# Block products, down projection and output tail of a hybrid decoder step: weight sums one unit ahead, f split at the front, two fused tail instructions

## The chip, the cores and the metric

One Trainium2 chip, one of its cores. The metric is the time of one execution of the whole program in device microseconds; the time shown is the median of three executions.

## The reference, cut to what matters

The program computes one layer of a decoder for 16 learned tokens and 512 prompt tokens in one sequence and 8 sequences of 8 new tokens (592 tokens, width 2048). After the mixer (retention and sliding-window attention) and its output projection, each token passes a gated feed-forward network of hidden width 5632 and a layer norm; the first 16 tokens are dropped from the result. The part that the change touches is:

```python
h = layer_norm(ALPHA * x + mixed @ w_out, ln_mix_g, ln_mix_b)
f = (jax.nn.silu(h @ w_ffn_gate) * (h @ w_ffn_up)) @ w_ffn_down
return layer_norm(ALPHA * h + f, ln_ffn_g, ln_ffn_b)
# layer_norm: (x - mean) * rsqrt(var + LN_EPS) * g + b, over the 2048 columns of a token
```

## The kernel before

All matrix products run on TensorE in a 32-bit format with fewer bits than the full one (fp32r). To keep precision, each operand is split into a high part (a cast, done by ScalarE) and a low part (the operand less the high part, done by VectorE), and each product is the sum of three: high by high, high by low, low by high. So TensorE's work is prepared tile by tile by ScalarE, then VectorE, and semaphores hand it on. In the last stages 576 tokens are left, in two halves of 288 columns.

**Block products (gate and up).** w_ffn_gate and w_ffn_up are worked off in 44 units, alternately gate (par 0) and up (par 1): a unit is 256 hidden columns by all 2048 inputs, seen as a 2 by 2 block matrix and multiplied in a scheme of 7 products instead of 8 (`product`, L997, j = 0 to 6). A product is 24 matmuls of 128x288 (8 rows of tiles, three terms each). Four weight sums per unit are needed (`weight_sum`, L1836): n = 0 makes t1, n = 1 overwrites a block of the raw weights, n = 2 makes t2 from t1, n = 3 updates t2. Products 1, 2, 3 and 4 read them. ScalarE casts the operand of product j (`weight_hi`, L1343), VectorE takes the low part (`weight_lo`, L1848), into a ring of three slots, so they run about one product ahead of TensorE. The raw weights of a unit (`unit_raw[par]`, L293) are loaded by SyncE (L559) when all seven low parts of the unit before the last one are done.

A product adds into a PSUM bank that an earlier one opened: product 2 goes on in bank 0 after product 0 has been copied out to cg or cu by ScalarE (`keep_part`, L1354, counted by part_kept). VectorE's `block` (L1856) then adds the other banks to the kept parts in four steps, during the first steps of the next unit; TensorE's product 6 waits for the first of them. After the up unit, `f_make` (L1875) multiplies cg by cu, and only then may the next gate unit's part be kept in cg (ScalarE waits for f_ready). f goes to device memory from GpSimd's queue, two row tiles of 128 at a time.

The order of all this is written out by hand: VectorE's `unit` (L1881) makes at step j the sums (n = 0 and 1 before the low part of product 1, n = 2 before that of product 2, n = 3 before that of product 3), then `weight_lo`, then the block steps of the unit before (`after_gate`, `after_up`, L1930 to 1939). Units 0 and 1 are written apart; the other 42 run in a loop of 7 laps of 3 pairs, on every engine.

**Down projection.** f comes back in 11 groups of 512 rows (f_raw, loaded by GpSimd's queue, L2213). A group is 4 iterations of 4 pieces of 24 matmuls, 16 pieces in all (`down`, L627). Piece by piece ScalarE casts the weights (`hi_d`), VectorE adds TensorE's result to yb (`add`) and takes the low part of the weights (`lo_d`). The f of the next group is split into fh and fl meanwhile, one of its 4 row blocks per iteration, at the end of the iteration (L1444 on ScalarE, `f_rest`, L1966, on VectorE). TensorE waits at the start of a group for all 4 row blocks (f_lo, L1031).

**Tail.** yb is turned back to token rows in 5 tiles of up to 128 tokens by 2048. VectorE makes mean and variance per tile, ScalarE the root, VectorE the reciprocal and a scaled mean; ScalarE normalises (L1475), VectorE multiplies by g (L2027), and the addition of b is shared: columns 1344 and up on VectorE (L2029), the rest on GpSimd (L2246). SyncE stores a tile when both are done.

Of the kernel before, what the change touches and what calls it, by code (L numbers as in the profile page):

```python
# [65 lines left out]
POOL_ROWS = 6  # L66
POOL_COLS = 1344
CACHE_SLOTS = 3
# [87 lines left out]
def hymba_step_kernel(nc, I, O):  # L156
# [10 lines left out]
    with ExitStack() as ctx:  # L167
# [307 lines left out]
        y_dev = sem("y_dev")  # L475
        y_scale = sem("y_scale")
        y_normed = sem("y_normed")
        y_gained = sem("y_gained")
        y_biased_a = sem("y_biased_a")
        y_biased_b = sem("y_biased_b")  # L480
        y_out = sem("y_out")
# [53 lines left out]
        def _(sp_):  # L535
# [62 lines left out]
            for tt, (t0, n) in enumerate(TT):  # L598
                sp_.wait_ge(y_biased_a, tt + 1)
                sp_.wait_ge(y_biased_b, tt + 1)  # L600
                dst = O["y_s"].rearrange("b t d -> (b t) d") if tt == 4 else O["y_p"][0, t0:t0 + n, :]
                sp_.dma_start(dst, yo[0:n, tt, :]).then_inc(y_out, 16)
# [466 lines left out]
        def _(act):  # L1069
# [357 lines left out]
            def hi_d(b, q):  # L1427
                hi(b, q, to=wh_d, of=raw_d)
# [10 lines left out]
            def downs(b0, f_count, gs, q_free):  # L1439

                with act.Fori(0, DN) as r:
                    for q in range(SLOTS):
                        hi_d(r + (b0 + 1), q)
                    act.wait_ge(f_in[gs], f_count)  # L1444
                    act.wait_ge(piece_used, q_free)
                    act.copy(fh[gs][:, bass.ds(r, 1), :], f_raw[gs][:, bass.ds(r, 1), :]).then_inc(f_hi, 1)

            act.wait_ge(product_done, UNITS * PROD)
# [21 lines left out]
            for tt, (t0, n) in enumerate(TT):  # L1470
                act.wait_ge(y_var, tt + 1)
                act.activation(small[0:n, 80 + tt:81 + tt], small[0:n, 90 + tt:91 + tt], ACT.Sqrt).then_inc(y_dev, 1)
            for tt, (t0, n) in enumerate(TT):
                act.wait_ge(y_scale, tt + 1)
                act.activation(yo[0:n, tt, :], yo[0:n, tt, :], ACT.Identity, bias=small[0:n, 110 + tt:111 + tt],  # L1475
                               scale=small[0:n, 80 + tt:81 + tt]).then_inc(y_normed, 1)


        @block.vector
        def _(dve):  # L1480
# [399 lines left out]

            def unit(u, par, slots, sets, before):  # L1881

                for j in range(PROD):
                    if j == 1:
                        weight_sum(u, par, 0, sets)
                        weight_sum(u, par, 1)
                    elif j == 2:
                        weight_sum(u, par, 2)
                    elif j == 3:
                        weight_sum(u, par, 3)  # L1890
                    weight_lo(u, par, j, slots[j])
                    before(j)
# [47 lines left out]

            unit(1, 1, [ring_slot(PROD + j) for j in range(PROD)], 32, after_gate(0))
            with dve.Fori(0, LAPS) as i:
                for n in range(LAP):
                    m = i * LAP + (n + 1)
                    for par in range(2):
                        v = 2 * (n + 1) + par
                        u = lap_unit(i, n, par)
                        unit(u, par, [(v * PROD + j) % RING for j in range(PROD)], m * 32 + 32,
                             after_gate(u - 1) if par else after_up(u - 1, m - 1))

# [25 lines left out]

            for r in range(DN):
                dve.wait_ge(h_in[r % 2], 16 * (r // 2 + 1))
# [5 lines left out]
                f_rest(1, r, KP + r + 1)  # L1984
# [34 lines left out]
            for tt, (t0, n) in enumerate(TT):  # L2019
                dve.wait_ge(y_dev, tt + 1)  # L2020
                c.link(dve.reciprocal(small[0:n, 80 + tt:81 + tt], small[0:n, 80 + tt:81 + tt]))
                dve.scalar_tensor_tensor(out=small[0:n, 110 + tt:111 + tt], in0=small[0:n, 100 + 2 * tt:101 + 2 * tt], scalar=-1.0,
                                         in1=small[0:n, 80 + tt:81 + tt], op0=ALU.mult, op1=ALU.mult).then_inc(y_scale, 1)
            dve.wait_ge(gain_in, 32)
            for tt, (t0, n) in enumerate(TT):
                dve.wait_ge(y_normed, tt + 1)
                dve.tensor_tensor(yo[0:n, tt, :], yo[0:n, tt, :], g_row[0:n, :], ALU.mult).then_inc(y_gained, 1)  # L2027
                dve.wait_ge(y_gained, tt + 1)
                dve.tensor_tensor(yo[0:n, tt, POOL_COLS:], yo[0:n, tt, POOL_COLS:], b_row[0:n, POOL_COLS:], ALU.add)\  # L2029
                    .then_inc(y_biased_a, 1)  # L2030


        @block.gpsimd
        def _(pool):
# [207 lines left out]
            for row, name in ((g_row, "ln_ffn_g"), (b_row, "ln_ffn_b")):  # L2242
                pool.dma_start(row[:, :], I[name].to_broadcast([P, D])).then_inc(gain_in, 16)
            for tt, (t0, n) in enumerate(TT):
                pool.wait_ge(y_gained, tt + 1)
                pool.tensor_tensor(yo[0:n, tt, 0:POOL_COLS], yo[0:n, tt, 0:POOL_COLS], b_row[0:n, 0:POOL_COLS], ALU.add)\  # L2246
                    .then_inc(y_biased_b, 1)
            pool.wait_ge(kv_out, 16 * (2 + 2 * DEC_B + 2))
# [24 lines left out]
```

## Time and profile before

| what | value |
|---|---|
| median of the runs (lowest, highest) | 2845.28 us (2844.78, 2846.93) |
| the profiled execution | 2837.38 us, its span 2835.8 us |
| TensorE matmul busy | 2592.2 us, 91% of the span |
| VectorE, ScalarE, GpSimd busy | 1527.0, 889.8, 343.5 us (54%, 31%, 12%) |
| chain of work that ended last | PE 78%, DVE 11%, ACT 5%, issue 4%, POOL 1% |
| mean granted clock of TensorE | 0.968 of full speed |
| block products | about 1078 to 2190 us of the span |
| down projection | about 2190 to 2792 us |
| tail | about 2792 us to the end |

The span runs from the first to the last instruction. PE is TensorE, PEld its weight loads, DVE VectorE, ACT ScalarE, POOL GpSimd, SP SyncE. An instruction is named by its line in the kernel; a wait is put down to the instruction that ended it last. Busy matmuls overlap: one of 128x288 is shown 0.29 us long, and they start 0.13 us apart. The chain follows the work back from the last instruction, at each step to what released it.

### The profile page before, as it was taken

Reading aid. Unit: us, or ns where it says so; the run is one execution under the profiler, and the core shown is the slowest. Engines: PE = TensorE matmul, PEld = TensorE weight load, DVE = VectorE, ACT = ScalarE, POOL = GpSimd, SP = SyncE. Lnnn points to the kernel's source line nnn. Section 1 sums busy time; section 2 is a strip of 40 time slices with the busy share of each in tenths; the row PEclk is TensorE's granted clock in tenths of the full one; section 3 lists DMA queues with packets and bytes.
Section 4 is the critical chain, followed back from the end, with each engine's and each line's share of the span. In section 5 each row is a group of like instructions: output and inputs, shape, how many; then the busy total and the mean of one; then the engine's idle time right before and its main releaser. Section 6 shows DMA issues by size and latency. Waiting matters only on the chain.

```text
span 2835.8 us, 48502 instructions
## 1 busy us (share of the span) xinstructions
PE 2592.2 (91%) x18737; PEld 2495.3 (88%) x18737; DVE 1527.0 (54%) x2176; ACT 889.8 (31%) x1445; POOL 343.5 (12%) x330
## 2 busy tenths in 40 slices
PE   6999999999999973999999898989899999999994
PEld 5989898988889963998999898989899999999994
DVE  6334343435665456665656565666666444444446
ACT  4223232224432233333333333333334222222223
POOL 4102121113330560000000000000000000000002
PEclk9999999999999986999999999999999999999997
DMA  5223232331222221233332232332334433333331
GB/s 159 85 83 106 84 104 88 101 99 53 64 58 77 74 94 61 98 106 98 98 107 98 89 108 86 98 107 98 107 98 145 147 95 109 92 98 94 91 106 69
DMA packets 326520, 271.85 MB, mean 96 GB/s; under 512 B 11472, under 2 KB 310944, under 8 KB 324912
## 3 DMA queue, kind: packets, MB, share of 16 engines
q1 hardware_dynamic: 309904, 208.70, 24.1%
q0 software_dynamic: 15760, 55.76, 5.7%
q10 hardware_dynamic: 688, 4.85, 0.5%
q8 instruction: 143, 2.34, 0.4%
q14 instruction: 25, 0.20, 0.0%
HBM read 236.69 MB, written 33.03 MB: 95 GB/s over the span
## 4 chain that ended last, share of the span: by engine, by line
PE 78%; DVE 11%; ACT 5%; issue 4%; POOL 1%; DMA 0%; DVEq 0%; ACTq 0%; POOLq 0%
PE G L634 20%; PE G L622 17%; PE G L1017 15%; PE A L1017 13%; PE G L648 7%; ACT uh L1352 3%; DVE t L1846 2%; PE A L754 1%; DVE unit_raw L1846 1%; ACT lg L1216 1%; DVE cu L1879 1%; PE A L712 1%; DVE yo L2027 1%; PE A L708 1%; PE A L741 1%
## 5 line engine op out<-in xcount | busy, mean ns | idle before, releaser
L1017 PE MATMUL G<-oph,uh 128*128 128x288 f32 x1232 | 379.7, 308 | 125.6 <-DVE ul L1854 64.2
L634 PE MATMUL G<-fh,wh_d 128*128 128x288 f32 x1408 | 421.0, 299 | 26.7 <-DVE fl L1969 26.7
L634 PE MATMUL G<-fl,wh_d 128*128 128x288 f32 x1408 | 419.3, 298 | 0.0
L634 PE MATMUL G<-fh,wl_d 128*128 128x288 f32 x1408 | 416.6, 296 | 0.0
L1486 DVE TENSOR_TENSOR wl<-raw,wh 128x512 fp32r<-128x512 f32 x200 | 164.0, 823 | 419.7 <-ACT wh L1077 419.4
L1017 PE MATMUL G<-opl,uh 128*128 128x288 f32 x1232 | 372.8, 303 | 0.0
L1017 PE MATMUL G<-oph,ul 128*128 128x288 f32 x1232 | 371.4, 301 | 0.0
L1017 PE MATMUL A<-oph,uh 128*128 128x288 f32 x1232 | 366.7, 298 | 0.0
L1017 PE MATMUL A<-opl,uh 128*128 128x288 f32 x1232 | 363.5, 295 | 0.0
L1017 PE MATMUL A<-oph,ul 128*128 128x288 f32 x1232 | 362.2, 294 | 0.0
L1017 PEld LDWEIGHTS G<-oph,uh 128*128 128x128 f32 x1232 | 240.5, 195 | 134.8 <-DVE ul L1854 70.5
L1854 DVE TENSOR_TENSOR ul<-unit_raw,uh 128x1024 fp32r<-128x1024 f32 x176 | 215.7, 1226 | 251.9 <-ACT uh L1352 251.5
L622 PE MATMUL G<-xh,wh 128*128 128x288 f32 (+1 forms) x1344 | 305.4, 308 | 6.0 <-issue 4.6
L634 PEld LDWEIGHTS G<-fh,wh_d 128*128 128x128 f32 x1408 | 268.1, 190 | 29.0 <-issue 26.5
L622 PE MATMUL G<-xl,wh 128*128 128x288 f32 (+1 forms) x1344 | 291.1, 298 | 0.0
L622 PE MATMUL G<-xh,wl 128*128 128x288 f32 (+1 forms) x1344 | 290.2, 297 | 0.0
L1077 ACT CAST wh<-raw 128x512 fp32r<-128x512 f32 x232 | 143.5, 620 | 460.3 <-PE G L622 331.5
L1975 DVE TENSOR_TENSOR yb<-yb,G 128x576 f32 (+1 forms) x160 | 120.8, 755 | 301.6 <-PE G L634 301.6
L1352 ACT CAST uh<-unit_raw 128x1024 fp32r<-128x1024 f32 x176 | 184.8, 1050 | 278.9 <-DVE unit_raw L1846 189.6
L634 PEld LDWEIGHTS G<-fl,wh_d 128*128 128x128 f32 x1408 | 269.3, 191 | 0.0
L634 PEld LDWEIGHTS G<-fh,wl_d 128*128 128x128 f32 x1408 | 268.4, 191 | 0.0
L1077 ACT CAST wh_d<-raw_d 128x512 fp32r<-128x512 f32 x176 | 109.4, 623 | 456.5 <-PE G L634 456.5
(275 smaller groups left out, 4806.3 us busy)
## 6 DMA issues: line engine op xcount, KB each, us to landing
unit_raw<-in_w_ffn_gate SPq DMA_DIRECT2D x44, 1024.0 KB, 6.4
unit_raw<-in_w_ffn_up SPq DMA_DIRECT2D x44, 1024.0 KB, 6.4
raw_d<-in_w_ffn_down SPq DMA_DIRECT2D x176, 256.0 KB, 2.7
raw<-in_w_in SPq DMA_DIRECT2D x168, 256.0 KB, 2.9
raw<-in_w_out SPq DMA_DIRECT2D x64, 256.0 KB, 2.7
f_dram<-cu POOLq DMA_DIRECT2D x22, 576.0 KB, 4.1
f_raw<-f_dram POOLq DMA_DIRECT2D x11, 1152.0 KB, 6.6
states<-in_state_ret POOLq DMA_DIRECT2D x32, 256.0 KB, 4.7
```

Source lines behind the costliest of these rows:

```text
L622: mm = pe.matmul(G[:, par, n, 0:nt], w[:, q, k, :], x[:, kk, t0 + n * nt:t0 + (n + 1) * nt], start=one, stop=(kk == KT - 1 and w is wl))
L634: mm = pe.matmul(G[:, q % 2, n, 0:NL], w[:, q, k, :], x[gs][:, k, n * NL:(n + 1) * NL], start=one, stop=(k == KP - 1 and w is wl_d))
L648: mm = pe.matmul(G[:, q // 2, n, 0:NL], w[:, q, k, :], x[:, kk, M0 + n * NL:M0 + (n + 1) * NL], start=one, stop=(q % 2 == 1 and k == KP - ...
L708: pe.matmul(A[0:n, 2, 0:DK], q_rot[:, k, t0:t0 + n], state[:, k, :], start=(k == 0), stop=False)
L712: mm = pe.matmul(A[:, 3, k * DK:(k + 1) * DK], kd[0:n, c % 2, k * P:(k + 1) * P], vt[0:n, c % 2, :], start=True, stop=True)
L1017: mm = pe.matmul(out, w[slot][:, k, :], x[:, k, :], start=(one and k == 0 and n == 0), stop=(k == HK - 1 and n == 2), skip_group_check=True)
L1077: act.copy(to[:, q], of[:, q]).then_inc(piece_hi, 1)
L1352: act.copy(uh[slot][:, :, :], src).then_inc(unit_hi, 1)
L1486: dve.tensor_tensor(to[:, q], of[:, q], f32(high[:, q]), ALU.subtract).then_inc(piece_lo, 1)
L1846: dve.tensor_tensor(out, x, y, ALU.add).then_inc(w_sum, 1)
L1854: dve.tensor_tensor(ul[slot][:, :, :], src, f32(uh[slot][:, :, :]), ALU.subtract).then_inc(unit_lo, 1)
L1975: return dve.tensor_tensor(y, y, gl(q % 2), ALU.add)
```

## The change

- Weight sums: in step j of a unit VectorE first takes the low part of product j; at j = 2 it then makes the unit's own sum 3, at j = 5 the sums 0 and 1 of the next unit, at j = 6 its sum 2; then the block steps as before. Sum 0 waits for the next unit's raw weights and for the low part of product 4 (t1 is free), sum 3 for the low part of product 2 (t2 is free). The sums of unit 1 are made within the written-out unit 0. The last of VectorE's 7 laps is written out behind a loop of 6, since its last unit has no next one.
- Down: on ScalarE and VectorE the split of a row block of the next f stands at the front of an iteration instead of its end.
- Tail: per tile VectorE makes mean and variance, then (y - mean) * g in one instruction, the reciprocal, then y * scale + b in one instruction. ScalarE's normalisation, the scaled mean and GpSimd's additions are gone.

```diff
@@ ScalarE, down
                 with act.Fori(0, DN) as r:
-                    for q in range(SLOTS):
-                        hi_d(r + (b0 + 1), q)
                     act.wait_ge(f_in[gs], f_count)
                     act.wait_ge(piece_used, q_free)
                     act.copy(fh[gs][:, bass.ds(r, 1), :], f_raw[gs][:, bass.ds(r, 1), :]).then_inc(f_hi, 1)
+                    for q in range(SLOTS):
+                        hi_d(r + (b0 + 1), q)
@@ VectorE, weight_sum
                 if n == 0:
                     dve.wait_ge(unit_in[par], sets)
-                elif n in (2, 3):
-                    dve.wait_ge(w_sum, u * 4 + (0, 0, 1, 3)[n])
+                    if not isinstance(u, int) or u > 0:
+                        dve.wait_ge(unit_lo, u * PROD - 2)
+                elif n == 2:
+                    dve.wait_ge(w_sum, u * 4 + 1)
+                elif n == 3:
+                    dve.wait_ge(w_sum, u * 4 + 3)
+                    dve.wait_ge(unit_lo, u * PROD + 3)
@@ VectorE, unit
-            def unit(u, par, slots, sets, before):
+            def unit(u, par, slots, before, next_sets):
                 for j in range(PROD):
-                    if j == 1:
-                        weight_sum(u, par, 0, sets)
-                        weight_sum(u, par, 1)
-                    elif j == 2:
-                        weight_sum(u, par, 2)
-                    elif j == 3:
+                    weight_lo(u, par, j, slots[j])
+                    if j == 2:
                         weight_sum(u, par, 3)
-                    weight_lo(u, par, j, slots[j])
+                    elif j == 5 and next_sets is not None:
+                        weight_sum(u + 1, 1 - par, 0, next_sets)
+                        weight_sum(u + 1, 1 - par, 1)
+                    elif j == 6 and next_sets is not None:
+                        weight_sum(u + 1, 1 - par, 2)
                     before(j)
@@ VectorE, unit 0 written out
             weight_lo(0, 0, 5, 0)
+            weight_sum(1, 1, 0, 32)
+            weight_sum(1, 1, 1)
             weight_lo(0, 0, 6, 0)
+            weight_sum(1, 1, 2)
...
-            with dve.Fori(0, LAPS) as i:
+            def lap(i, last=False):
...
+            with dve.Fori(0, LAPS - 1) as i:
+                lap(i)
+            lap(LAPS - 1, last=True)
@@ VectorE, down (the first group likewise)
                     b = r + b0
+                    f_rest(gs, r, r + (f_count + 1))
                     for q in range(SLOTS):
                         add(b, q, bass.ds(r * 4 + q, 1)).then_inc(g_free[q % 2], 1)
                         lo_d(b + 1, q)
-                    f_rest(gs, r, r + (f_count + 1))
@@ VectorE, tail, for each tile behind its mean and variance
-            for tt, (t0, n) in enumerate(TT):
+                if tt == 0:
+                    dve.wait_ge(gain_in, 32)
+                dve.scalar_tensor_tensor(out=yo[0:n, tt, :], in0=yo[0:n, tt, :], scalar=small[0:n, 100 + 2 * tt:101 + 2 * tt],
+                                         in1=g_row[0:n, :], op0=ALU.subtract, op1=ALU.mult).then_inc(y_gained, 1)
                 dve.wait_ge(y_dev, tt + 1)
                 c.link(dve.reciprocal(small[0:n, 80 + tt:81 + tt], small[0:n, 80 + tt:81 + tt]))
...
                 dve.wait_ge(y_gained, tt + 1)
-                dve.tensor_tensor(yo[0:n, tt, POOL_COLS:], yo[0:n, tt, POOL_COLS:], b_row[0:n, POOL_COLS:], ALU.add)\
-                    .then_inc(y_biased_a, 1)
+                dve.scalar_tensor_tensor(out=yo[0:n, tt, :], in0=yo[0:n, tt, :], scalar=small[0:n, 80 + tt:81 + tt],
+                                         in1=b_row[0:n, :], op0=ALU.mult, op1=ALU.add).then_inc(y_done, 1)
```

## Rows read from the trace of the kernel before

**Rows 1.** Waits of the whole span: who, for whom, us in total, times, longest.

```profile
PEld G L1017 <- ACT cg L1359: 21.5, 15, 1.4
PE G L634 <- DVE fl L1969: 26.7, 10, 2.8
```

**Rows 2.** Loop branches by line: duration in ns, least, median, most.

```profile
L1024 PEldq COMPARE_BRANCH  x7: 76/5582/5861, 1306.7 to 2187.7; - x7
L1039 PEldq COMPARE_BRANCH  x4: 76/208/208, 2347.2 to 2674.9; - x4
L1942 DVEq COMPARE_BRANCH  x7: 50/56/56, 1300.6 to 2181.7; - x7
```

**Rows 3.** Timeline of VectorE in the tail: start us, us, what, idle before.

```profile
2797.17 0.15 DVE L2017 TENSOR_SCALAR small<-small 128x1 f32<-128x1 f32 x1
...
2801.24 2.29 DVE L2027 TENSOR_TENSOR yo<-yo,g_row 128x2048 f32<-128x2048 f32 x1 [1.18 <-ACT yo L1475]
...
2822.23 5.10 DVE L2027 TENSOR_TENSOR yo<-yo,g_row 64x2048 f32<-64x2048 f32 x1
```

**Rows 4.** Timeline of GpSimd in the tail, its last instruction of work.

```profile
2827.41 3.71 POOL L2246 TENSOR_TENSOR yo<-yo,b_row 64x1344 f32<-64x1344 f32 x1 [2.22 <-DVE yo L2027]
```

**Rows 5.** Timeline of VectorE around the start of a gate unit, 1250 to 1276.

```profile
1254.03 1.23 DVE L1854 TENSOR_TENSOR ul<-unit_raw,uh 128x1024 fp32r<-128x1024 f32 x1 [1.53 <-ACT uh L1352]
1257.53 1.23 DVE L1854 TENSOR_TENSOR ul<-unit_raw,uh 128x1024 fp32r<-128x1024 f32 x1 [2.27 <-ACT uh L1352]
...
1266.71 1.23 DVE L1854 TENSOR_TENSOR ul<-t,uh 128x1024 fp32r<-128x1024 f32 x1 [1.12 <-ACT uh L1352]
1267.85 0.45 DVE L1872 TENSOR_TENSOR cu<-cu,A 128x288 f32<-128x288 f32 x1
1268.33 1.36 DVE L1879 TENSOR_TENSOR cu<-cg,cu 128x1152 f32<-128x1152 f32 x1
1269.61 1.22 DVE L1846 TENSOR_TENSOR t<-t,unit_raw 128x1024 f32<-128x1024 f32 x1
...
1275.11 1.23 DVE L1854 TENSOR_TENSOR ul<-unit_raw,uh 128x1024 fp32r<-128x1024 f32 x1 [0.80 <-ACT uh L1352]
```

**Rows 6.** Timeline of ScalarE in the same gate unit.

```profile
1265.63 1.05 ACT L1352 CAST uh<-t 128x1024 fp32r<-128x1024 f32 x1 [2.79 <-DVE t L1846]
1269.78 0.40 ACT L1359 COPY cg<-G 128x288 f32<-128x288 f32 x1 [3.10 <-DVE cu L1879]
```

**Rows 7.** Timeline of TensorE: products 0, 1 (its last matmul) and 2 there.

```profile
1262.47 0.30 PE L1017 MATMUL G<-oph,uh 128*128 128x288 f32 x1
...
1268.74 0.29 PE L1017 MATMUL G<-oph,ul 128*128 128x288 f32 x1
1270.23 0.40 PE L1017 MATMUL G<-oph,uh 128*128 128x288 f32 x1 [1.20 <-ACT cg L1359]
```

**Rows 8.** Loads of raw weights (L563), all 88: us from issue to landing.

```profile
DMA to landing us min/median/max: 5.1/6.4/9.6
```

**Rows 9.** Timeline of VectorE in the second unit's first step (two low parts).

```profile
1138.60 2.47 DVE L1854 TENSOR_TENSOR ul<-unit_raw,uh 128x1024 fp32r<-128x1024 f32 x2 [6.16 <-ACT uh L1352]
```

**Rows 10.** Stretches, down: length, busy, clock, DMA; nine full groups summed; one iteration.

```profile
sum 489.41, PE 465.39 PEld 463.31 DVE 219.95 ACT 110.48 POOL 6.86; mean PE 51.71 PEld 51.48 DVE 24.44 ACT 12.28 POOL 0.76
...
2190.11:2243.43 53.32, 50.68 (x385) 50.45 (x384) 27.56 (x40) 12.27 (x20) 3.22 (x5) 1.00 0.52 163
2732.84:2785.00 52.16, 52.16 (x391) 52.12 (x391) 24.72 (x37) 13.35 (x24) 0.00 (x0) 0.97 0.25 84
2364.85:2377.51 12.66, 12.66 (x98) 12.66 (x97) 6.11 (x9) 3.07 (x5) 0.00 (x0) 1.00 0.29 83
```

**Rows 11.** Timeline of all engines at the start of a down group.

```profile
2350.80 0.76 DVE L1969 TENSOR_TENSOR fl<-f_raw,fh  x1
...
2352.08 0.40 PE L634 MATMUL G<-fh,wh_d 128*128 128x288 f32 x1 [2.73 <-DVE fl L1969]
```

**Rows 12.** Instructions of L1592 (a scalar per partition, one input in PSUM): duration in ns.

```profile
L1592 DVE SCALAR_TENSOR_TENSOR states<-states,hcs,A x32: 739/743/743, 182.4 to 622.2; 128x512 f32<-128x512 f32 x32
```

More of the change, by code:

```diff
@@ L66 @@
 POOL_ROWS = 6
-POOL_COLS = 1344
 CACHE_SLOTS = 3
@@ L475, in hymba_step_kernel @@
         y_dev = sem("y_dev")
-        y_scale = sem("y_scale")
-        y_normed = sem("y_normed")
         y_gained = sem("y_gained")
-        y_biased_a = sem("y_biased_a")
-        y_biased_b = sem("y_biased_b")
+        y_done = sem("y_done")
         y_out = sem("y_out")
@@ L598, in _ @@
             for tt, (t0, n) in enumerate(TT):
-                sp_.wait_ge(y_biased_a, tt + 1)
-                sp_.wait_ge(y_biased_b, tt + 1)
+                sp_.wait_ge(y_done, tt + 1)
                 dst = O["y_s"].rearrange("b t d -> (b t) d") if tt == 4 else O["y_p"][0, t0:t0 + n, :]
@@ L1472, in _ @@
                 act.activation(small[0:n, 80 + tt:81 + tt], small[0:n, 90 + tt:91 + tt], ACT.Sqrt).then_inc(y_dev, 1)
-            for tt, (t0, n) in enumerate(TT):
-                act.wait_ge(y_scale, tt + 1)
-                act.activation(yo[0:n, tt, :], yo[0:n, tt, :], ACT.Identity, bias=small[0:n, 110 + tt:111 + tt],
-                               scale=small[0:n, 80 + tt:81 + tt]).then_inc(y_normed, 1)
         @block.vector
@@ L1939, in after_up @@
                 return at_step
-            unit(1, 1, [ring_slot(PROD + j) for j in range(PROD)], 32, after_gate(0))
-            with dve.Fori(0, LAPS) as i:
+            unit(1, 1, [ring_slot(PROD + j) for j in range(PROD)], after_gate(0), 2 * 32)
+            def lap(i, last=False):
                 for n in range(LAP):
@@ L1947, in _ @@
                         u = lap_unit(i, n, par)
-                        unit(u, par, [(v * PROD + j) % RING for j in range(PROD)], m * 32 + 32,
-                             after_gate(u - 1) if par else after_up(u - 1, m - 1))
+                        unit(u, par, [(v * PROD + j) % RING for j in range(PROD)],
+                             after_gate(u - 1) if par else after_up(u - 1, m - 1),
+                             None if last and n == LAP - 1 and par else m * 32 + (32 + 32 * par))
+            with dve.Fori(0, LAPS - 1) as i:
+                lap(i)
+            lap(LAPS - 1, last=True)
             def lo_d(b, q):
@@ L1977, in _ @@
             for r in range(DN):
+                f_rest(1, r, KP + r + 1)
                 dve.wait_ge(h_in[r % 2], 16 * (r // 2 + 1))
@@ L1983, in _ @@
                     lo_d(B_FFN + r + 1, q)
-                f_rest(1, r, KP + r + 1)
             def downs(b0, gs, f_count):
@@ L2018, in _ @@
                                   ALU.add).then_inc(y_var, 1)
-            for tt, (t0, n) in enumerate(TT):
+                if tt == 0:
+                    dve.wait_ge(gain_in, 32)
+                dve.scalar_tensor_tensor(out=yo[0:n, tt, :], in0=yo[0:n, tt, :], scalar=small[0:n, 100 + 2 * tt:101 + 2 * tt],
+                                         in1=g_row[0:n, :], op0=ALU.subtract, op1=ALU.mult).then_inc(y_gained, 1)
                 dve.wait_ge(y_dev, tt + 1)
                 c.link(dve.reciprocal(small[0:n, 80 + tt:81 + tt], small[0:n, 80 + tt:81 + tt]))
[L2022 to L2027, printed above, removed]
                 dve.wait_ge(y_gained, tt + 1)
-                dve.tensor_tensor(yo[0:n, tt, POOL_COLS:], yo[0:n, tt, POOL_COLS:], b_row[0:n, POOL_COLS:], ALU.add)\
-                    .then_inc(y_biased_a, 1)
+                dve.scalar_tensor_tensor(out=yo[0:n, tt, :], in0=yo[0:n, tt, :], scalar=small[0:n, 80 + tt:81 + tt],
+                                         in1=b_row[0:n, :], op0=ALU.mult, op1=ALU.add).then_inc(y_done, 1)
         @block.gpsimd
@@ L2243, in _ @@
                 pool.dma_start(row[:, :], I[name].to_broadcast([P, D])).then_inc(gain_in, 16)
[L2244 to L2247, printed above, removed]
             pool.wait_ge(kv_out, 16 * (2 + 2 * DEC_B + 2))
```

## The prediction

> **What bounds the kernel now.** I read the chain of waits first: by the table above TensorE holds 78% of it, VectorE 11%, ScalarE 5%. Any gain must therefore be TensorE standing still, or work behind its last matmul. The list of waits names two repeated stalls that belong to the parts changed here: 15 of 1.43 us in the block products (21.5 us on the weight-load side), until ScalarE has copied cg out of G, and 10 of about 2.7 us in the down stage (26.7 us), until VectorE has written fl [rows 1]. A third stall, at the edge of the three-pair loop, is TensorE's own branch of 5.6 us [rows 2]; nothing in the change touches it. Behind the last matmul stands the tail, bound by VectorE and GpSimd taking turns [rows 3, 4].
>
> **Part 1, weight sums one unit ahead.** In the gate unit that starts at 1262.47, product 2 may not start until cg is kept, cg not until f is made (L1879), f not until product 6 of the up unit is in (L1872). VectorE reaches L1872 only at 1267.85, since two sums stand ahead of the split of product 1 and a third ahead of that of product 2, with ScalarE's cast between each pair. Product 1's last matmul starts at 1268.74, product 2's first at 1270.23; 0.13 of that is a matmul's spacing, so 1.36 is lost [rows 5 to 7].
> With the first three sums made before, the cast for product 2 waits only for product 6. A matmul is 0.29 long at 0.13 spacing, so that product's end is seen some 0.16 to 0.18 after 1262.47, and the cast starts at 1262.65. The split follows a cast's start by 1.08 (1265.63 to 1266.71) and takes 1.23: done at 1264.96. The fourth sum now waits for that split's own end (0.04 like the gap before L1879): 1265.00. L1872 follows 1.14 later at 1266.14, L1879 0.48 later at 1266.62 (before: 1268.33, so 1.7 earlier), cg's copy 1.45 after it at 1268.07, the weight load of product 2 another 0.45 later at 1268.52. The weight load of an unstalled product would start with the last matmul before it, 1268.74. So the stall goes entirely, with only 0.2 us to spare. I take the 21.5 us [rows 1], bounded by 15 x 1.36 = 20.4 and, with the slow second matmul after a stall, 22. If the chain is 0.5 longer than I add up, 15 x 0.3 = 4.5 of it stays; I allow 0.5 for that.
> What moves with it: three sums per unit, 3.42 us of VectorE (1.22 each, 1.14 apart), now sit before the splits of product 6 and of the next unit's product 0. There VectorE idled 1.53 and 2.27 us, 3.80 together, for ScalarE [rows 5]. So 0.38 is left and the split of product 0 (behind it the block sum for which TensorE's product 6 waits) keeps its time. The split of product 6 slips by 0.75 and the next weight load with it; that load has about 20 us until it is read and lands in 5.1 to 9.6 [rows 8]. A load issued later is nearer to TensorE's loop edge, where code is fetched too: 0 to 0.5 us on each of 6 edges, 0.5 taken in all.
> In the first two units there is no such room: the third sum falls between the splits of product 6 and of unit 1's product 0, which ran in one piece from 1138.60, and pushes back by 1.14 the block sum behind them, for which TensorE stands; the 6.16 us that VectorE idled before take only the other two [rows 9]: +1.0, bounds 0 and 1.2.
> VectorE's lap loop loses one of 7 laps to straight code and gains two waits a unit. Its branch costs 0.05 us now [rows 2]; I count nothing.
>
> **Part 2, f split at the front.** In steady state nothing moves on ScalarE or VectorE: the split that closed row block r's iteration now opens that of r+1, the same place, but handles the rows one iteration earlier. So fl for a group is complete some 12.7 us before TensorE wants it. An iteration without a wait takes 12.66, a group 50.64. Nine groups from stall to stall took 489.41 [rows 10], 33.6 more than 9 x 50.64: that is stalls and stretches behind them in which the granted clock is at 1.2 instead of 2.4 GHz. The first group, at 1.00 throughout, has 2.7 over (53.32); the stretch behind the last stall, at a mean of 0.97 over 52.16 us, lost 0.03 of it, 1.6. Sum 37.8. Without the wait TensorE does not stop, so I take the half-clock stretches as gone too; 26.7 [rows 1] is the low bound without them.
> What is late next? The waits for wl_d and for G are kept four pieces ahead by work that does not move. Between fl's end (2351.56) and TensorE's start (2352.08) lies another 0.5 us, its sequencer's loop entry [rows 11]; inside a group the same work at each iteration's edge costs nothing (12.66 is 96 matmuls at 0.132 [rows 10]), so I take 0, bound 10 x 0.5 = 5. The loop's outer edge, until now under the stall, branched in 0.08 to 0.21 us, all four times [rows 2].
> The Trainium skill ("Runtime: NRT & Kernel Launch", section on instruction fetch mechanics) says that a taken branch to code outside a small window of pages stops the engine for a fetch, and prefetch only runs straight on. By that rule the loop edge laid bare here could cost what the lap edge does, which would be the code-fetch rival below; the trace's branch times speak against it for this loop and for it only at the lap edge. f's loads start one iteration earlier, on GpSimd's queue where nothing else stands behind them; nothing waits for them.
>
> **Part 3, the tail.** Before, a tile costs VectorE one multiply and a short add; the multiply takes 2.29 us alone and 5.10 beside GpSimd's share of the add (2801.24 and 2822.23) [rows 3]. GpSimd's last add ends at 2831.12 [rows 4]. After, GpSimd has none, and a tile is two fused instructions of 128x2048 on VectorE. No such one is in the trace; with two tensors and a scalar of its own 128x512 take 0.743 [rows 12], and 1152 against 288 columns cost 1.36 against 0.45 [rows 5], 1.05 ns a column: 0.743 + 1536 x 1.05 = 2.36 from above, 2.29 (the plain multiply, equal in columns) from below; I take 2.29 as the nearest in size. Start to start that is 2.2, twice, and I allow 0.56 for the three small instructions of a tile and the waits between them (one takes 0.15, [rows 3]): 4.96 a tile. The first starts at 2797.24, behind the instruction at 2797.17; the fifth ends at 2797.24 + 4 x 4.96 + 4.67 = 2821.75. That is 9.4 earlier (bounds 8.7 and 9.6), and the last store behind it is the same. ScalarE's five normalisations vanish; they were hidden behind VectorE but for the first (2.1 us, inside the 9.4).
>
> **Sum** against the profiled execution (2837.38, span 2835.8): -21.5 - 37.8 - 9.4 + 1.0 + 0.5 + 0.5 = -66.7. The median of the runs shown, 2845.28, lies 7.9 above the profiled one; I put the same difference on it: 2778.6, say 2779.
>
> **Rivals.**
> A. The gate stall only shrinks. For it: the spare 0.2 us, and a chain of five hand-overs. Against: each comes from a row. At half the stall left 2779 + 10 = 2789.
> B. The clock falls in the down stage all the same. For: a mean of 0.97 behind a stall. Against: the first group, which no stall opens, shows 1.00 [rows 10]. 37.8 - 26.7 = 11 comes back: 2790.
> C. Code fetch at a laid-bare loop edge, TensorE's outer down loop or VectorE's grown lap loop. Against: [rows 2]. Four or five edges at 5.6: 2779 + 25 = 2804.
> D. Parts of the change do not do what they say (the tail's fused instructions run like the 5.10 us ones, 10 x 2.8 = 28): 2807. Against: GpSimd is idle there, and 0.743 is no slower than other work of that size.
> E. The other sign. The moved sums wait for a weight load one unit earlier than the splits did; if it is late, VectorE stands with the split of product 6, that of the next product 0 and the block sum queued behind, and TensorE's product 6 waits in each of 42 units. The 0.38 us of room decides; the gain is eaten at 66.7 / 42 = 1.6 us a unit, and at 2 us the time is 2779 + 84 = 2863. For: the room is small. Against: the load issued at about 1255.3 is read at 1276.3 [rows 5] and takes at most 9.6 [rows 8].
> F. More than forecast: short waits of TensorE in the block products that my sum leaves alone shrink too, since ScalarE and VectorE are less late. One matmul's spacing, 0.13, in each of 42 units is 5.5: 2773.
>
> **How the numbers follow.** Forecast 0.68, A 0.11, B 0.05, C 0.04, D 0.03, E 0.02, F 0.07. The forecast's own range is 2774 (upper bounds of the gains, no cost at the start) to 2788 (loop entry 5, chain 4). Taking in F, A and B gives 2771 to 2796, with C, D, E and their mixtures left out. A difference of 0.2%, 5.7 us, is about what a measurement of this kernel can tell from none: faster by more 0.96, within 0.01, slower 0.03.
>
> **What would show it.** Right: no wait of TensorE on cg or fl in the list of waits, but still six of about 7 us at the lap edge; pairs inside a lap 1.4 us shorter; groups of the down stage at 50.6 us and clock 1.00; L2027's successors at 2.29 us, and about 5.0 us for a tile of the tail instead of the 6 now. Wrong: a wait on the new product 2 or product 6, VectorE's splits standing on ScalarE less than before with TensorE late, a branch of some us at L1039, or fused instructions well above 2.36.

## Result and profile after

The changed kernel takes 2769.26 us (median of 4 runs, 2766.51 to 2770.78), the kernel before 2845.57 (4 runs, 2844.78 to 2846.93): ratio 0.973, 95% interval 0.9713 to 0.9747, or -76.3 us. I had forecast 2779, from 2771 to 2796. The direction and every part came as argued; the time lies 1.7 us under the range.

The profiled execution of the changed kernel took 2770.78 us, span 2768.9. Against the profiled execution of before (2837.38, span 2835.8) that is -66.6; the sum of the prediction was -66.7. So the part-by-part working met the profile, almost to the digit by some luck (the tail gave 0.6 us less than its term, the other two parts 0.4 more), and what failed is the one step behind it, from the profile to the median of the runs.

The stages in the two timelines, from the start of a matmul to the start of another. Block products: first to last. Down: from its first matmul to the last one ahead of the first turning of yb (at 2753.3 us before), since from there on the rest of the last group and the turning of yb alternate. The third row is all that is behind that matmul, the tail with it; the start of the block products moved by 0.4 us.

| us | before | after | difference | forecast |
|---|---|---|---|---|
| block products | 1111.58 | 1091.74 | -19.8 | -19.5 (-21.5 + 1.0 + 0.5 + 0.5) |
| down | 563.39 | 525.54 | -37.9 | -37.8 |
| behind that matmul, to the end | 82.5 | 73.6 | -8.8 | -9.4 |

The list of waits after, of TensorE (PE) and its weight loads (PEld): us in total, times, longest.

```profile
PEld G L1012 <- DVE ul L1849: 71.5, 7, 33.6
...
PEld G L1012 <- issue: 41.5, 6, 7.6
PE G L1012 <- issue: 40.1, 6, 7.4
...
PE G L1012 <- DVE cg L1859: 5.1, 1, 5.1
```

No line of TensorE waiting for cg from ScalarE and none for fl is left: both stalls of [rows 1] are gone, 15 and 10 of them. The six lap edges stay. The last line is product 6 of unit 0 at the start, 4.1 us before and 5.1 now: the +1.0 of the prediction.

What a gate stall was worth is read from the first lap, which has three of them and no lap edge: TensorE alone from its first to its last matmul, before and after.

```profile
1169.53:1308.84 139.31, 135.77 (x1010) 1.00 0.32 104
```

```profile
1169.69:1304.68 134.99, 134.99 (x1009) 1.00 0.32 107
```

That is 4.32 us for three stalls, 1.44 each, 21.6 for all 15; TensorE does not stop in the lap any more.

The stretches of the down stage after (length, busy time of each engine, granted clock, DMA share, GB/s): the whole stage, and nine full groups.

```profile
2169.72:2695.26 525.54, 525.54 (x3985) 525.54 (x3984) 254.81 (x374) 126.14 (x205) 10.05 (x14) 1.00 0.37 113
2220.26:2676.14 455.88, 455.88 (x3458) 455.88 (x3457) 220.36 (x324) 110.72 (x180) 5.24 (x7) 1.00 0.34 101
```

Nine groups take 455.88, that is 50.65 each, against 489.41 in [rows 10]; TensorE is busy in all of it at clock 1.00. The 0.5 us of loop entry [rows 11], which I took as hidden, is hidden, and the outer edge branches as before:

```profile
L1034 PEldq COMPARE_BRANCH  x4: 76/208/208, 2319.7 to 2623.7; - x4
L1019 PEldq COMPARE_BRANCH  x7: 83/5460/6203, 1302.5 to 2167.4; - x7
L1951 DVEq COMPARE_BRANCH  x6: 50/56/56, 1296.6 to 2017.8; - x6
```

The tail after, VectorE's timeline, first tile and last instruction; the ones between repeat it:

```profile
2739.10 0.15 DVE L2021 TENSOR_SCALAR small<-small 128x1 f32<-128x1 f32 x1
2739.17 2.34 DVE L2025 SCALAR_TENSOR_TENSOR yo<-yo,small,g_row 128x2048 f32<-128x2048 f32 x1
2741.43 0.16 DVE L2028 RECIPROCAL small<-small 128x1 f32<-128x1 f32 x1
2741.62 2.35 DVE L2030 SCALAR_TENSOR_TENSOR yo<-yo,small,b_row 128x2048 f32<-128x2048 f32 x1
2743.89 0.26 DVE L2020 BATCH_NORM_AGGREGATE small<-ostats 128x2 f32<-128x24 f32 x1
...
2744.26 2.34 DVE L2025 SCALAR_TENSOR_TENSOR yo<-yo,small,g_row 128x2048 f32<-128x2048 f32 x1
...
2761.93 2.34 DVE L2030 SCALAR_TENSOR_TENSOR yo<-yo,small,b_row 64x2048 f32<-64x2048 f32 x1
```

A fused instruction takes 2.34 or 2.35, a tile 5.09 from start to start (2739.17 to 2744.26), where I had 2.29 and 4.96. The work behind the small instruction of [rows 3] ends 25.2 us after it, before 34.0 (the end of GpSimd's add in [rows 4]): -8.8.

### The profile page after: what moved, and what is told of

Its sections match the earlier page's. It is cut to its first block, busy times and chain, and to the rows that moved or that the text cites. A ratio compares the mean times of both kernels' runs of the same rounds, so it can differ in the third digit from the quotient of the medians.

```text
span 2768.9 us, 48550 instructions
## 1 busy us (share of the span) xinstructions
PE 2576.9 (93%) x18737; PEld 2486.2 (90%) x18737; DVE 1522.2 (55%) x2171; ACT 884.2 (32%) x1440; POOL 324.5 (12%) x325
## 3 DMA queue, kind: packets, MB, share of 16 engines
q8 instruction: 143, 2.34, 0.3%
## 4 chain that ended last, share of the span: by engine, by line
PE 88%; DVE 7%; ACT 3%; issue 2%; POOL 1%; DMA 0%; DVEq 0%; ACTq 0%; POOLq 0%
PE G L629 20%; PE G L1012 18%; PE A L1012 18%; PE G L617 18%; PE G L643 7%; PE A L749 1%; ACT lg L1211 1%; PE A L707 1%; DVE ul L1849 1%; PE A L703 1%; PE A L736 1%; ACT uh L1347 0%; POOL xl L2043 0%; DVE yo L2030 0%; PE A L799 0%
## 5 line engine op out<-in xcount | busy, mean ns | idle before, releaser
L1849 DVE TENSOR_TENSOR ul<-t,uh 128x1024 fp32r<-128x1024 f32 x132 | 160.5, 1225 | 215.8 <-ACT uh L1347 215.8
L617 PEld LDWEIGHTS G<-xh,wh 128*128 128x128 f32 x1344 | 215.9, 189 | 30.8 <-issue 27.7
```

What stands on the lines that cost most here:

```text
L617: mm = pe.matmul(G[:, par, n, 0:nt], w[:, q, k, :], x[:, kk, t0 + n * nt:t0 + (n + 1) * nt], start=one, stop=(kk == KT - 1 and w is wl))
L1849: dve.tensor_tensor(ul[slot][:, :, :], src, f32(uh[slot][:, :, :]), ALU.subtract).then_inc(unit_lo, 1)
```

## Experiments

The question is why the runs of before lie 8 us above its profile and those of after do not. Four theories are named in the first expectation.

**e0: the kernel before, unchanged.**

> The kernel before, unchanged, profiled a second time. Open: its timed runs (2844.8 to 2846.9 us) lie some 8 us above its one profiled execution (2837.4 us, span 2835.8); the changed kernel has no such difference. Theory H (half clock behind the stalls of the down stage differs from execution to execution): this profile has a span other than 2835.8, by about 1.6 us for each stall more or fewer behind which the granted clock shows 1.2 GHz; FFN products (first to last matmul, 1111.6 us) and the tail (82.5 us) stay within 1 us, and only the down stage (563.4 us) differs. With a half-clock stretch behind all ten stalls the down stage would be near 570 and the time 2844. Theory T (the difference sits in the tail, where VectorE and GpSimd share rows): the tail is longer than 82.5 us, the down stage 563.4. Theory G (the gate stalls): the FFN products are longer than 1111.6. Theory P (the profile itself makes an execution 8 us shorter): span 2835.8 again, all stages as before, timed runs 2845 again.

Measured: 2845.32 us against 2845.39, ratio 0.9997 (0.9988 to 1.0006). Its profiled run took 2839.19 us, span 2837.6. The eleven runs reach from 2837.03 to 2848.14. The second profile beside the first one; TensorE alone from the start of unit 0 to the start of its product 6, the last one, and in the rest of the block products, first of before and then of e0:

```profile
1078.23:1141.58 63.35, 27.89 (x145) 0.74 0.11 34
...
1141.58:2189.82 1048.24, 990.94 (x7248) 0.98 0.31 103
```

```profile
1076.72:1143.46 66.74, 31.36 (x145) 0.68 0.10 32
...
1143.46:2191.64 1048.18, 990.64 (x7248) 0.98 0.31 103
```

Unit 0 is 3.4 us longer at a lower mean clock; the rest is equal, and the unit starts 1.5 us sooner. The down stage is 563.38, as in the first profile, so what theory H asked of this profile, a down stage of another length, did not come; nor did the equal span of theory P. The block products are longer, as theory G would have it, but not in the gate stalls; this profile does not decide between the theories.

The runs themselves do more. Of before and e0 together 44 executions are listed with span and mean granted clock. The four at 0.967 or 0.968 have spans of 2835.4 to 2838.1 us, the thirteen at 0.965 2842.0 to 2844.6, the seven at 0.963 2845.0 to 2848.3. The thirteen at 0.966 lie between (2838.4 to 2843.9), with some overlap: the executions in which TensorE was granted less of its clock are the slower ones, though this does not say in which stage. The profile of [rows 10] was at 0.968, one of the shortest.

**e1, e2, e3: one part of the change alone.** e1 has the weight sums one unit ahead, e2 the f split at the front, e3 the new tail; each is that part of the diff shown above.

> The kernel before with part 1 alone (weight sums one unit ahead). By the profiles the FFN products fall from 1111.6 to 1091.7 us, so -19.8 us in the profiled span. Theories H and T: timed against before also -19.8, 2825.7 us, and its timed runs still lie some 8 us above a profile like the first one. Theory G (the extra belongs to the gate stalls): -28 to -30, about 2816 us. Theory P (constant offset of timed runs): -19.8.

> The kernel before with part 2 alone (f split at the front of an iteration). By the profiles the down stage falls from 563.4 to 525.5 us, -37.9. Theory H: timed against before -46 to -48, about 2798 us, its timed runs within 2 us of its own profile. Theories T, G and P: -37.9, about 2807.6 us, its timed runs still about 8 us above what its profile gives.

> The kernel before with part 3 alone (tail in two fused VectorE instructions a tile). By the profiles the stretch from the last weight-by-f matmul to the end falls from 82.5 to 73.6 us, -8.8. Theories H and G: timed against before -8.8, about 2836.7 us. Theory T: -17 to -19, about 2828 us. Theory P: -8.8, unless the offset goes with the old tail's stores.

| alone | us, median | ratio, 95% | difference | by the profiles |
|---|---|---|---|---|
| e1 sums | 2824.37 | 0.9932 (0.9918 to 0.9945) | -21.0 | -19.8 |
| e2 split | 2800.31 | 0.9841 (0.9827 to 0.9854) | -45.1 | -37.9 |
| e3 tail | 2834.30 | 0.9959 (0.9945 to 0.9972) | -11.1 | -8.8 |

The three differences add up to -77.2, the whole change to -76.3, so nothing shows that the parts touch each other, within intervals of 4 us to either side. The interval of e2 (-49 to -41 us) leaves out -37.9; those of e1 (-23 to -16) and e3 (-16 to -8) hold what the profiles say and leave out theories G (-28) and T (-17). e2's median is also the time of its own profiled run (2800.06), as theory H asked and P did not; e3, which keeps the down stalls, lies 6.3 us above its own (2828.01). So the extra belongs to the down stalls. e1 still has those ten stalls, and its profile caught the case that the profile of before had missed. The 5 us behind each of the ten stalls, TensorE alone: length, busy time, granted clock, DMA share, GB/s. First the kernel before:

```profile
2243.43:2248.43 5.00, 5.00 (x38) 1.00 0.86 275
2297.10:2302.10 5.00, 5.00 (x28) 0.71 0.87 274
2352.07:2357.07 5.00, 4.99 (x38) 1.00 0.88 287
2405.78:2410.78 5.00, 4.99 (x26) 0.66 0.87 287
2461.01:2466.01 5.00, 5.00 (x28) 0.72 0.84 275
2515.94:2520.94 5.00, 5.00 (x38) 1.00 0.84 273
2569.61:2574.61 5.00, 5.00 (x26) 0.66 0.85 275
2624.82:2629.82 5.00, 5.00 (x28) 0.71 0.86 275
2679.64:2684.64 5.00, 4.99 (x38) 1.00 0.19 56
2732.85:2737.85 5.00, 5.00 (x26) 0.66 1.00 404
```

And e1, three of its ten, which all lie between 0.50 and 0.69:

```profile
2221.44:2226.44 5.00, 5.00 (x27) 0.66 0.87 273
...
2331.76:2336.76 5.00, 5.00 (x27) 0.68 0.87 281
2386.87:2391.87 5.00, 5.00 (x21) 0.50 0.89 281
```

The stalls are equally long in both (2.9 to 3.1 us from one matmul to the next, the last 2.6). In before four of them are followed by full clock, 38 matmuls in 5 us, and six by a stretch at 1.2 GHz, 26 to 28 matmuls; in e1 all ten are (in e0's profile six, in e3's seven). The whole down stage of e1 then takes 572.44 instead of 563.39, at a mean clock of 0.96:

```profile
2167.86:2740.30 572.44, 545.82 (x3985) 0.96 0.34 104
```

That is 9.1 us, and 2837.4 + 9.1 = 2846.4 is where the runs of before lie (2845.4). The time of e1's profiled run, 2824.36, is its median.

**e6: the stalls stay, the idleness goes.** Before, with dummy matmuls in the ten down stalls:

```
+ def warm():
+     for _ in range(18):
+         pe.matmul(A[:, 0, 0:NL], ops_hl[5][0][:, 0, 0:P], ops_hl[4][0][:, 0, :], start=True, stop=True)
  def downs(g, gs):
+     warm()
      wait_apart(pe, f_lo, g * KP + KP)
```

and the same ahead of the two last waits for f_lo; ahead of the first batch TensorE also waits for the last block sum, so that the bank of A is free.

> The kernel before, and in each of its ten stalls of the down stage TensorE first runs 18 matmuls of 128x288 on old data into a free bank of A (2.4 us at full clock, about 3 us the stall), and only then waits for fl. The work that the reference asks for is unchanged. Theory H (half the clock behind the stalls is what differs from execution to execution): the waits stay and the groups still start 3 us late, but no stretch at 1.2 GHz follows: the down stage, 563.4 us in two profiles of before and 572.4 in that of e1, comes to 554.5 (563.4 - 8.9), with or without luck, and the timed runs fall by 7 + 9 = 16 us, to about 2829, lying within 3 us of the profile. Rival (the slow matmuls behind a stall are a cost of restarting the pipeline after the wait and come whatever TensorE did before): down stage 563 to 572 as before, time 2845.

Measured: 2833.02 us (2828.89 to 2834.87) against 2845.14, ratio 0.9955 (0.9941 to 0.9968), -12.1. The down stage of its profile:

```profile
2190.44:2745.42 554.98, 551.92 (x4165) 549.73 (x4164) 254.45 (x374) 125.65 (x205) 10.07 (x14) 1.00 0.35 107
```

554.98 at clock 1.00, where 554.5 was expected: each group still starts 3.0 us late, but behind none of the ten stalls does the clock fall. The rival, a restart cost that comes whatever TensorE did before, is out. In the runs the gain is 12 and not 16, with 16 inside the interval (9 to 17): runs at 2829 and runs at 2833 to 2835, about as far apart as the two lengths of unit 0 in e0, which e6 leaves alone (its profile, at 2829.48, has the short one). The profiles of before and e6 differ by 8.4 us in the down stage, so of the 7.9 us between the runs and the profile of before e6 accounts for 3.7 (0.7 to 8.4), where e2 accounts for 7.2 (3.6 to 11.3).

**e12: the changed kernel, unchanged, a second profile.**

> The changed kernel, unchanged, profiled a second time. Reading so far: an execution of the kernel before differs from the next by two things, how many of the ten stalls of the down stage are followed by 1.2 GHz (down stage 563.4 to 572.4 us) and whether the matmuls after the second and third product of unit 0 run at 1.2 GHz (the products from unit 0 to the start of its product 6's stall take 59.0 or 62.4 us, in all profiles so far one or the other). The changed kernel has only the second and the length of the six lap edges left: down stage 525.54 again, the stretch of unit 0 59.0 or 62.4, timed runs 2764 to 2772. If the down stage differs from 525.5, the reading is wrong.

Measured: 2770.71 us (2766.89 to 2773.85). The down stage is 525.54 again, the stretch of unit 0 58.9, and the profiled run (2772.10) again lies a little above the median and not below it. The highest run is 2 us above what I had expected; the block products were 1089.41 instead of 1091.74, and TensorE reached them 3.7 us later (1081.58 instead of 1077.85), so the stages before them vary by some us as well.

**e11: how much room part 1 had.** The changed kernel with the third sum of a unit back ahead of the split of product 2:

```
  for j in range(PROD):
+     if j == 2:
+         weight_sum(u, par, 2)
      weight_lo(u, par, j, slots[j])
...
-     elif j == 6 and next_sets is not None:
-         weight_sum(u + 1, 1 - par, 2)
```

and unit 1's third sum is taken out of unit 0.

> The changed kernel with the third weight sum of a unit back where it was, ahead of the split of product 2; the first two stay one unit ahead. By the prediction's chain cg's copy had 0.2 us to spare before TensorE's product 2; the sum takes 1.14 of VectorE. If the chain is right: 15 stalls of 0.9 to 1.1 us come back in the gate units, 14 to 17 us, and the start of unit 1 gets its 1.0 us back: +13 to +16, about 2783 us. Rival (the chain has more room than added up): fewer or shorter stalls, under +8. Rival (two sums ahead are enough because ScalarE's cast comes first): -1, 2768.

Measured: 2774.41 us (2773.03 to 2778.06) beside 2770.71 of e12 on the same chip, +4 with an uncertainty of about as much, so the trace has to say what it is. My +13 to +16 was wrong, by the way the sum's 1.14 was charged; the time is the one of the first rival, but the reason is not that the chain had more room. TensorE at the start of a gate unit's product 2, e11:

```profile
1411.58 0.29 PE L1012 MATMUL G<-oph,ul 128*128 128x288 f32 x1
1412.05 0.40 PE L1012 MATMUL G<-oph,uh 128*128 128x288 f32 x1 [0.17 <-ACT cg L1354]
1412.29 0.30 PE L1012 MATMUL G<-opl,uh 128*128 128x288 f32 x1
```

The first matmul comes 0.34 late (0.47 instead of 0.13) and the second 0.11, 0.44 in all, 15 times. VectorE from the split of product 1 on, first in the changed kernel and then in e11:

```profile
1402.16 1.23 DVE L1849 TENSOR_TENSOR ul<-unit_raw,uh 128x1024 fp32r<-128x1024 f32 x1 [1.03 <-ACT uh L1347]
1403.30 0.45 DVE L1864 SCALAR_TENSOR_TENSOR cu<-cu,A 128x288 f32<-128x288 f32 x1
1405.47 1.23 DVE L1849 TENSOR_TENSOR ul<-t,uh 128x1024 fp32r<-128x1024 f32 x1 [1.72 <-ACT uh L1347]
```

```profile
1403.36 1.22 DVE L1849 TENSOR_TENSOR ul<-unit_raw,uh 128x1024 fp32r<-128x1024 f32 x1 [1.03 <-ACT uh L1347]
1404.50 0.45 DVE L1864 SCALAR_TENSOR_TENSOR cu<-cu,A 128x288 f32<-128x288 f32 x1
1404.86 1.22 DVE L1841 TENSOR_TENSOR t<-t,unit_raw 128x1024 f32<-128x1024 f32 x1
1407.20 1.23 DVE L1849 TENSOR_TENSOR ul<-t,uh 128x1024 fp32r<-128x1024 f32 x1 [1.12 <-ACT uh L1347]
```

From one split to the next it is 3.31 without the sum and 3.84 with it: more than half of the sum falls into the time in which VectorE stands for ScalarE's cast anyway (1.72 of idleness in the first). The chain gets 0.53 longer, TensorE 0.34 late: 0.2 us were to spare, as the prediction had it. So in the gate units the third sum is worth about 6 us of the 21.6 (15 x 0.41 to 0.44; the first lap takes 136.21 instead of 134.99), less the 1.0 that it costs at unit 1; the first two carry the other 15.

**e5, e7, e8: what is left.** The six lap edges, the largest stall after the change, and a small one ahead of each product 6. e5 writes TensorE's laps out:

```
- with pe.Fori(0, LAPS) as i:
+ for i in range(LAPS):
```

> The changed kernel, TensorE's seven laps written out as straight code instead of a loop. Theory H and the reading of the branch rows (TensorE's own branch back to the start of a long loop stands 5.6 us, and its stall is followed by 1.2 GHz): the six edges (6.46 to 7.66 us, 41.9 together, 41.1 without a matmul's spacing) and the slow stretches behind them (13.3 in the profile of after) go: -54, about 2715 us. Rival (fetching seven times the code costs as much along the way): time within 10 us of 2769, the stalls spread over the laps. Rival (the edge hides another wait that comes out, such as a late weight split): stalls at the same places, shorter, ending on VectorE; -20 to -40.

Measured: 2719.28 us (2718.36 to 2721.93), ratio 0.956 to before (0.9547 to 0.9573), -50 to the changed kernel where -54 was expected. From the last matmul ahead of the first edge's place to the end of the block products, first the changed kernel, then e5:

```profile
1304.68:2169.59 864.91, 824.80 (x6051) 0.97 0.31 103
```

```profile
1304.32:2117.24 812.92, 812.92 (x6051) 1.00 0.33 110
```

Not one stall comes back and the clock stays at 1.00: the rival, that the longer code costs as much along the way, is out. The stretch is 52.0 us shorter. Each lap is 0.38 longer than the first one of the changed kernel (135.37 against 134.99), at the start of product 6, which is the 2 us missing to 54; in e8 that is gone too. The price of a lap edge is its 7 us and the slow stretch behind it, 1.7 to 2.8 us. The Trainium skill ("Runtime: NRT & Kernel Launch", section on instruction fetch mechanics) says that prefetch runs straight on and a taken branch out of the window stands for a fetch; the L1019 branch of 5.46 us and its absence here agree. In the profiles the DMA queue of instructions moved 143 packets for the changed kernel and 124 for e5.

e7 puts VectorE's first two block sums of a unit ahead of the split of the next unit's product 0, and unit 1's third weight sum behind that split; e8 does this and the straight laps.

```
  for j in range(PROD):
+     if j == 0:
+         before(0)
      weight_lo(u, par, j, slots[j])
+     if j == 0 and isinstance(u, int) and u == 1:
+         weight_sum(u, par, 2)
...
-     before(j)
+     if j:
+         before(j)
```

> The changed kernel, VectorE's first two block sums of a unit put ahead of the split of the next unit's product 0, and in unit 1 the third weight sum behind that split. In the trace of after TensorE starts product 6 of a unit inside a lap about 0.12 us late (a spacing of 0.24 and one of 0.15 instead of 0.13), and product 6 of unit 0 stands 5.42 us. If the block sum is what product 6 waits for: 42 x 0.12 = 5 us in the laps, and at the start the +1.03 that the change had cost and 1.1 more: -7, about 2762 us. Rival (the 0.12 is the entry of a wait in TensorE's sequencer, met or not): only the start's 2 us, 2767. Rival (the split of product 0, now 0.8 later, comes late for TensorE): slower than 2769.

> Both edits together on the changed kernel: straight laps on TensorE and block sums first. If they add up: -54 - 7 = -61, about 2708 us. Theory H also says that its timed runs differ less among themselves than those of before (10 us from lowest to highest in 15 runs) or of after (4 us in 4), since only the stalls at the start of the block products are left: under 4 us.

Measured: e7 2763.24 us (2762.34 to 2766.11), about -6 to -7; e8 2710.67 (2710.11 to 2714.11), -59 to the changed kernel's 2769 to 2771. e7 as expected: product 6 did wait for the block sum. In e7's profile the first lap takes 134.27 instead of 134.99, 0.12 a unit, and TensorE's stop ahead of product 6 of unit 0 is 3.14 instead of 5.42 us. e8 is 1 to 2 us short of its -61, and its spread, 4.0 us, just misses the "under 4".

**e9, e10: dummy matmuls between the products of unit 0 too.** e9 adds them to e8, e10 to e6:

```
+ if par == 0 and j:
+     for _ in range((0, 120, 16, 16, 40, 16, 16)[j]):
+         pe.matmul(A[:, 0, 0:NL], ops_hl[0][0][:, 0, 0:P], ops_hl[0][0][:, 1, :], start=True, stop=True)
  product(par, par, j, ring_slot(par * PROD + j), first=(par == 0))
```

> The kernel with straight laps and block sums first (2710.7 us), and dummy matmuls in the six stalls between the products of unit 0. Half-clock stretches there go: -8 in an execution of the shorter kind, -11 in one of the longer, about 2702 us, runs within 3 us of each other. Rival (TensorE's speed there is not on the path, since VectorE's splits and sums of the operands set the pace): 2710, no change.

> The kernel before with dummy matmuls of 128x288 in the ten down stalls, and dummies in the six stalls between the products of unit 0 as well (120, 16, 16, 40, 16, 16 of them, each batch shorter than the stall that it fills). If half-clock matmuls are all that differs between executions of before: down stage 555, the products of unit 0 no longer of two lengths but about 51 to 52 us (59.0 less 1.35 + 1.55 + 1.65 + 1.65 + 1.8, the slow stretches on whose end the next cast waits), time 8 to 10 us under the 2833 us of the kernel with the down stalls alone filled, about 2824, with runs within 3 us of each other. Rival (the two lengths come from the DMAs or from ScalarE): runs still in two groups 3.4 us apart.

Measured: e9 2705.49 us (2703.84 to 2708.24), ratio 0.9514 to before (0.9501 to 0.9527): -5 where -8 to -11 was expected. Its 120 dummies end 3.7 us ahead of product 1, which still ran at 1.2 GHz and took 5.69 us, where a product at full clock takes 3.17; that is 2.5 of what is missing. It is the fastest kernel here, 139 us under before and 65 under the change. e10 took 2795.41 (2794.59 to 2800.06): -38 to e6 instead of -9. The extra is not in unit 0, which took 56.1 us up to the stop ahead of product 6, where 51 to 52 was expected. The lap edges, which the edit does not touch, fell from about 7 us to 3.0 to 3.4. The first edge, last matmul before and first behind, in before and then in e10:

```profile
1308.84 0.29 PE L1017 MATMUL A<-oph,ul 128*128 128x288 f32 x1
1315.82 0.60 PE L1017 MATMUL G<-oph,uh 128*128 128x288 f32 x1 [6.69 <-issue]
```

```profile
1303.13 0.29 PE L1017 MATMUL A<-oph,ul 128*128 128x288 f32 x1
1306.15 0.39 PE L1017 MATMUL G<-oph,uh 128*128 128x288 f32 x1 [2.72 <-DVE cu L1880]
```

Six edges are 21.9 us shorter in all, and the six laps behind them 6.0. The branch itself changed little:

```profile
L1027 PEldq COMPARE_BRANCH  x7: 76/4987/5235, 1301.0 to 2154.0; - x7
```

What is gone is a second stop of TensorE's sequencer behind the branch (3.3 us from the first instruction behind it to the next at the first edge of before, 0.06 in e10). The queue of instructions shows a packet less: within the wait of the first edge (packets, MB, share of 16 engines), first before, then e10:

```profile
q8 instruction: 2, 0.03, 2.5%
```

```profile
q8 instruction: 1, 0.02, 2.3%
```

It is two packets at every edge of before and one at every edge of e10, 16 KB each; at the first edge of before the second one lies within the second stop (1312.4 to 1315.7). So the second stop looks like a second fetch of code. The 224 dummy matmuls ahead of the loop shift its code; that its place decides whether the second fetch is waited for is my reading and was not tried by itself. For the question of the two lengths e10 decides little: four of five runs lie within 1.1 us, one is 4.4 higher.

## Why the prediction was right in its parts and wrong in its time

- **Gate stalls**: gone, with 0.2 us to spare as worked out (e11). The first lap says 21.6 us for the 15 stalls, against 21.5. The other terms of the -19.8 are small: at the start the 1.0 us at product 6 of unit 0 came, but unit 2 starts only 0.5 later, lap edges cost 0.8 more and the slow stretches behind them 0.4 more, which differ from profile to profile. The 0.5 for a chain too long was not needed. Rival A did not come, nor E; nor F, since the 0.12 us ahead of each product 6 stayed until e7.
- **Down**: -37.9 against -37.8, the clock term with it. Rivals B and C did not come: no stall, no fall of the clock, and branches of 0.08 to 0.21 us.
- **Tail**: -8.8 against -9.4. The fused instruction was mis-sized by 0.05 to 0.06 (2.34 to 2.35, inside my bounds) and the small ones by 0.03 a tile.
- **The step that failed** is the last: "The median of the runs shown, 2845.28, lies 7.9 above the profiled one; I put the same difference on it." The prediction gave no reason for carrying that term over. It was no offset of the measurement: the medians of the changed kernel lie 1.4 to 1.5 below its profiled runs. About half of it by e6 (3.7 us) and nearly all of it by e2 (7.2), with wide intervals on both, was half-clock work behind the very stalls that part 2 removes: the profile of before caught six such stretches of ten, e1's profile shows ten. Removing the stalls removes the variable part too, so in the runs part 2 is worth 45 us (41 to 49) and not 38. Had I taken the clock term of all ten stalls, the sum would have been -66.7 - 9.1 = -75.8, and 2845.3 - 75.8 = 2769.5; that this meets the result to a fraction of a us is hindsight and partly luck, since e6 puts less than 9 there.
- The lower end of the forecast's own range was mis-added too: the upper bounds of the gains (22, 37.8, 9.6) without any cost give 2776, not 2774. It does not bear on what failed.
- The trace of before had the evidence. In [rows 10] one stretch behind a stall stood at 0.97, and I added up what was lost without asking how many of ten equal stalls had lost it. Four had not; that is a size which can differ in the next execution.
- **Open**: why the profiled executions of before fell into the shorter kind twice (six of ten, and the same six), what decides at one stall whether the clock falls, and how the rest of the 7.9 us divides between unit 0 and the stages ahead of the block products. The runs that were not profiled have only a span and a mean clock, so their down stages were not seen.

## What to carry to other kernels

A profile is one execution. Before a sum made in it is put on a median, ask which of its terms vary from one execution to the next, and whether the change removes those terms; an offset between profile and median belongs to some stage and may leave with it. Where equal stalls of TensorE are followed by full clock in one place and half in another, price all of them at the half. If a stall can't be removed, matmuls on dead data that fill it keep the clock (e6); a batch that ended 3.7 us early did not (e9).

## What the runs showed that I had not expected

- Stalls of one length, 2.9 to 3.1 us, are followed by 1.2 GHz six times of ten in two executions, seven in a third and ten of ten in a fourth; the price is 1.3 to 2.8 us each.
- The products of unit 0 come in two lengths, 63.35 and 66.74 us up to the start of product 6 in the kernel before, the longer one at a lower granted clock (0.68 against 0.74).
- The edge of the long TensorE loop cost 6.1 to 7.8 us in eight kernels and 3.0 to 3.4 in a ninth with the same loop (e10), with one packet of instructions in the wait instead of two.
